# Value and gate projections of a recurrent mixing stage as three split products, with the stage's loads reordered

### What is the reference?

```python
def rwkv7_time_mix(h, mu, w_in, w0, w2, a0, a2, k_k, k_a, r_k, gn_w, gn_b, w_out):
    xx = jnp.pad(h, ((0, 0), (1, 0), (0, 0)))[:, :-1] - h
    widths = (WIDTH_A, DECAY_LORA, WIDTH_A, WIDTH_A, ICLR_LORA, WIDTH_A)
    outs = []
    off = 0
    for i, wd in enumerate(widths):
        outs.append((h + xx * mu[i]) @ w_in[:, off:off + wd])
        off += wd
    r, wdn, k, v, adn, gp = [o.astype(jnp.float32) for o in outs]
...
    kk = (k * k_k).reshape(B, T, H, N)
    kk = kk / jnp.maximum(jnp.linalg.norm(kk, axis=-1, keepdims=True), 1e-12)
    k = k * (1.0 + (a - 1.0) * k_a)
...
    _, y = lax.scan(step, S0, (r4, d4, k4, v4, kk4, b4))
...
    y = ((y - mean) * lax.rsqrt(var + GN_EPS)).reshape(B, T, D) * gn_w + gn_b
    bonus = jnp.sum(r.reshape(B, T, H, N) * k.reshape(B, T, H, N) * r_k, axis=-1, keepdims=True) * v.reshape(B, T, H, N)
    y = (y + bonus.reshape(B, T, D)) * jax.nn.silu(gp)
    return y.astype(h.dtype) @ w_out
```

### Which lines change?

The value and gate projections become split products. Their mixes get a high half on ScalarE and a low half on VectorE (`high_half`, `low_half`), their eight units of weights are cut like those of later stages, with the high halves in pages 15 to 17. The arena has one page more; the group norm's rows now live in it, and are loaded after the second half of the gate has been copied. The bonus operand moves to page 12. The three conditioning panels that stood between value and gate and behind the gate all follow the gate's weights in the stream, and their sums on VectorE move behind the inverse's first factors.

```diff
--- before.py
+++ after.py
@@ -33,7 +33,7 @@
 FF = 4 * D
 SLOT = 4096
 SLOTS = 4
-PAGES = 17
+PAGES = 18
 ADA_PANELS = 28
 MLA_SCALE = float((DV + RD) ** -0.5)
 TWO_PI = 2.0 * np.pi
@@ -122,7 +122,7 @@
         arena = sb("arena", [P, PAGES, 2048])
         cc = sb("cc", [P, NCONST])
         pc = sb("pc", [P, NPARAM])
-        gn = sb("gn", [P, 2, D])
+        gn = arena[:, 17, :].rearrange("p (a d) -> p a d", a=2)
         small = sb("small", [P, 1360])
         pos_i = sb("pos_i", [P, TB], I32)
 
@@ -200,7 +200,7 @@
         khat, bhat, xx, hT = page(5, KT), page(6, KT), page(7, KT), page(8, KT)
         mix = {"k": page(9, KT), "w": page(10, KT), "a": page(16, KT), "r": page(10, KT), "v": page(9, KT), "g": page(10, KT)}
         LW, AA, KK, EE = page(11, KT), page(12, KT), page(13, KT), page(14, KT)
-        EN, bonus_p = page(8, KT), page(16, KT)
+        EN, bonus_p = page(8, KT), page(12, KT)
         Kt, Bt = page(7, TB), page(10, TB)
         PK = arena[:, 11:13, :].rearrange("p g b -> p (g b)").rearrange("p (b h j a t) -> p b h j a t", b=TB, h=2, j=8, a=2)
         PB = arena[:, 8:10, :].rearrange("p g b -> p (g b)").rearrange("p (b h j a t) -> p b h j a t", b=TB, h=2, j=8, a=2)
@@ -280,6 +280,7 @@
         AF = page(9, 2).rearrange("p a (k t) -> p a k t", k=4)
 
         Y_PAGES, O1_PAGES, H2_PAGES, O3_PAGES = (8, 9, 8), (11, 9, 11), (11, 5, 11), (11, 5, 11)
+        V_PAGES, G_PAGES, VG_UNITS = (9, 2, 9), (10, 13, 10), (16, 17, 15)
         HKV_PAGES, HB_PAGES, MLSTM_PAGES, MLP_PAGES = (16, 15, 16), (12, 11, 12), (8, 5, 7), (8, 5, 8)
         AF_HI, AF_LO = (arena_parts[n][:, :].rearrange("p (a k t) -> p a k t", a=2, k=4) for n in (6, 9))
         RL = page(10, 2).rearrange("p a (k t) -> p a k t", k=4)
@@ -690,15 +691,14 @@
                     ins = mm(b[:, jj * T:(jj + 1) * T], con("pair_ones"), bhat[:, 2 * i + jj, :], start=True, stop=True)
                 ins.then_inc(filled(("kk_ss", i)), 1)
 
-            def project_rows(name, n, half):
-
-                project_tok((name, half), wt(panel((name, half)), 512), mix[name],
-                            wait=("mix", 8 * n) if half == 0 else None)
-                panel_used()
+            stage[0] = "rwkv"
+
+            def project_rows(name, pages, half):
+
+                split_tok((name, half), split_parts(pages), VG_UNITS, wait=(name + "_split", 0) if half == 0 else None)
 
             for half in range(2):
-                project_rows("v", 4, half)
-            ada(2)
+                project_rows("v", V_PAGES, half)
 
             pe.wait_ge(sem("bonus_p"), 1)
             b = claim("bonus")
@@ -708,7 +708,7 @@
                              start=True, stop=True)
             ins.then_inc(filled("bonus"), 1)
 
-            project_rows("g", 5, 0)
+            project_rows("g", G_PAGES, 0)
             pe.wait_ge(sem("hats"), 1)
 
             def turn(name, tile):
@@ -738,8 +738,8 @@
 
             turn("kt", lambda j: khat[:, j, :])
             turn("at", lambda j: AR[:, j, 0, :])
-            project_rows("g", 5, 1)
-            ada(1)
+            project_rows("g", G_PAGES, 1)
+            ada(3)
             turn("bt", lambda j: bhat[:, j, :])
 
             def tiles64(product, lhs, rhs):
@@ -945,7 +945,7 @@
                 if name == "k1":
                     split_blocks(name, split_parts(HKV_PAGES), (14, 1, 2, 6), "hT_b", beside_k1)
                 for half in range(2 if name != "k1" else 0):
-                    split_tok((name, half), split_parts((HKV_PAGES, HB_PAGES)[src]), (8, 10, 13))
+                    split_tok((name, half), split_parts((HKV_PAGES, HB_PAGES)[src]), (10, 13, 8))
                     if (name, half) == ("g1", 0):
                         pe.wait_ge(sem("k1_rope"), 1)
                         transposes("k1T", K1)
@@ -1409,8 +1409,6 @@
             scaled("hT_a", hT, par("norm_a"))
             act_.dma_start(cond_row, cond_d.to_broadcast([P, D])).then_inc(sem("cond_loaded"), 16)
             act(cond, par("cond"), ACT.Silu).then_inc(ac.step("cond"), 1)
-            for a in range(2):
-                act_.dma_start(gn[:, a, :], gn_d[a:a + 1, :].to_broadcast([P, D])).then_inc(sem("gn_rows"), 16)
             act_.wait_ge(sem("cond_loaded"), 16)
             act(cond_row, cond_row, ACT.Silu).then_inc(ac.step("cond"), 1)
             act_.wait_ge(sem("angles"), 1)
@@ -1429,6 +1427,15 @@
                         j = 2 * i + jj
                         act(dst[:, j, :], bank(("za", i, a))[:, jj * T:(jj + 1) * T], ACT.Sigmoid, bias=par(base)[:, j:j + 1]).then_inc(
                             ac.frees(("za", i, a)) if jj else ac.step(), 1)
+            def high_half(name, pages, ready):
+
+                value, hi = page(pages[0], KT), split_parts(pages)[0]
+                for i in range(4):
+                    act_.wait_ge(*ready(i))
+                    act(hi[:, 2 * i:2 * i + 2, :], value[:, 2 * i:2 * i + 2, :], ACT.Copy).then_inc(ac.step(name + "_hi"), 1)
+
+            high_half("v", V_PAGES, lambda i: (sem("mix"), 34 + 2 * i))
+            page_used.update({15: (sem("k_mixed"), 8), 16: finished("lora")})
             for h in range(2):
                 act_.wait_ge(sem("kkr"), 4 * h + 4)
                 act(bhat[:, 4 * h:4 * h + 4, :], KK[:, 4 * h:4 * h + 4, :], ACT.Square).then_inc(ac.step("kk_sq"), 1)
@@ -1441,6 +1448,8 @@
                         if jj == 0:
                             ins.then_inc(ac.step(), 1)
                     ins.then_inc(ac.frees(("r", half, i)), 1)
+                    if (half, i) != (0, 0):
+                        split(unit_of["v", half] + 1 - half)
             for i in range(4):
                 act_.wait_ge(*finished(("kk_ss", i)))
                 act(bhat[:, 2 * i:2 * i + 2, :], bank(("kk_ss", i))[:, :].rearrange("p (a t) -> p a t", a=2), ACT.Ln,
@@ -1457,11 +1466,16 @@
                 act(LW[:, s, :], LW[:, s, :], ACT.Exp, scale=-KAPPA).then_inc(ac.step(), 1)
                 act_.wait_ge(*ac.last)
                 act(EE[:, s, :], EE[:, s, :], ACT.Exp, scale=-KAPPA).then_inc(ac.step("exps"), 1)
+                if h == 0:
+                    split(unit_of["v", 1] + 1)
             act(F[:, :, 0:3], F[:, :, 0:3], ACT.Exp, scale=-KAPPA).then_inc(ac.step("exps"), 1)
             for half in range(2):
                 for tb in range(TB):
                     copy(Vr[:, tb, half * 512:(half + 1) * 512], ("v", half, tb))
 
+            high_half("g", G_PAGES, lambda i: (sem("ar_done"), 8))
+            split(unit_of["g", 1])
+
             def gate_half(half):
 
                 for tb in range(TB):
@@ -1476,6 +1490,8 @@
             turned("kt", Kt)
             turned("at", At)
             gate_half(1)
+            for a in range(2):
+                act_.dma_start(gn[:, a, :], gn_d[a:a + 1, :].to_broadcast([P, D])).then_inc(sem("gn_rows"), 16)
             turned("bt", Bt)
             for g in range(4):
                 copy(TI[:, g].rearrange("p j t -> p (j t)"), ("T0", g))
@@ -2011,26 +2027,44 @@
 
                 ts(mid[:, j % 2, :], AA[:, j, :], par("ka")[:, j:j + 1], one_m_ka[:, j:j + 1], ALU.mult, ALU.add).then_inc(dv.step(), 1)
                 dve.wait_ge(*dv.last)
-                tt(khat[:, j, :], khat[:, j, :], mid[:, j % 2, :], ALU.mult).then_inc(dv.step(), 1)
+                tt(khat[:, j, :], khat[:, j, :], mid[:, j % 2, :], ALU.mult).then_inc(dv.step("k_mixed"), 1)
+
+            def low_half(name, pages):
+
+                value, (hi, lo) = page(pages[0], KT), split_parts(pages)
+                for i in range(4):
+                    js = slice(2 * i, 2 * i + 2)
+                    dve.wait_ge(sem(name + "_hi"), i + 1)
+                    tt(lo[:, js, :], value[:, js, :], hi[:, js, :].bitcast(F32), ALU.subtract).then_inc(dv.step(name + "_split"), 1)
+
+            low_half("v", V_PAGES)
+            split(unit_of["v", 0])
             mixes("g", 5)
+            split(unit_of["v", 0] + 1)
             for i in range(4):
                 s = slice(2 * i, 2 * i + 2)
                 dve.wait_ge(sem("kk_root"), i + 1)
                 stt(KK[:, s, :], bhat[:, s, :], 1e12, KK[:, s, :], ALU.min, ALU.mult).then_inc(dv.step(), 1)
                 dve.wait_ge(*dv.last)
                 tt(bhat[:, s, :], KK[:, s, :], AA[:, s, :], ALU.mult).then_inc(dv.step(), 1)
+            split(unit_of["v", 1])
+            dve.wait_ge(*dv.last)
             dve.wait_ge(*evacuated(("r", 1, 1)))
             for j in range(KT):
                 ins = stt(bonus_p[:, j, :], AR[:, j, 1, :], par("rk")[:, j:j + 1], khat[:, j, :], ALU.mult, ALU.mult)
                 ins.then_inc(dv.step("bonus_p" if j == KT - 1 else None), 1)
-            dve.wait_ge(*dv.last)
+            split(unit_of["v", 1] + 1)
+            dve.wait_ge(sem("bonus_p"), 1)
             dve.wait_ge(sem("exps"), 3)
             for j in range(KT):
                 tt(AR[:, j, 1, :], AR[:, j, 1, :], EE[:, j, :], ALU.mult).then_inc(dv.step(), 1)
```

(10 more changed lines are left out.)

### What did one profiled run look like?

One profiled execution on the slowest core, in us unless ns is written; L12 is line 12 of the kernel. 1 busy time (PEld: TensorE's weight loads), 2 busy tenths in 40 slices (PEclk: granted clock), 3 DMA queues, 4 the chain that ended last, 5 costly groups with the idle time before them and its releaser, 6 DMA issues.

```text
span 1088.4 us, 19623 instructions
## 1 busy us (share of the span) xinstructions
PE 1033.8 (95%) x8482; PEld 875.8 (80%) x8482; DVE 703.3 (65%) x1178; ACT 512.2 (47%) x788; POOL 33.9 (3%) x31
## 2 busy tenths in 40 slices
PE   5999999899999999999999999999799899999997
PEld 5784679887788887877676999999589769899995
DVE  6778247737889867735576656766487856444544
ACT  3325132136554594544445545554455746544542
POOL 0000024300000100000000000000000000000000
PEclk9999999999999999999998999999899999999999
DMA  9763400522465452543365577677726464545420
GB/s 380 286 257 145 155 1 12 227 81 80 155 238 226 155 233 79 221 175 146 134 252 232 203 286 284 240 296 308 313 80 220 167 230 175 215 163 218 161 78 39
DMA packets 15222, 205.41 MB, mean 189 GB/s; under 512 B 1816, under 2 KB 1816, under 8 KB 2976
## 3 DMA queue, kind: packets, MB, share of 16 engines
q1 hardware_dynamic: 14544, 202.55, 48.7%
q10 hardware_dynamic: 592, 1.61, 0.4%
HBM read 203.10 MB, written 1.05 MB: 188 GB/s over the span
## 4 chain that ended last, share of the span: by engine, by line
PE 82%; DVE 9%; DMA 4%; ACT 3%; issue 2%; SPq 0%; DVEq 0%; ACTq 0%
PE bank L451 18%; PE bank L453 18%; PE bank L452 18%; PE bank L749 5%; PE bank L545 5%; PE bank L400 4%; DMA ring<-in_stream 3%; DVE slot_parts L1879 1%; PE bank L655 1%; PE bank L558 1%; PE bank L733 1%; DVE arena L2337 1%; PE bank L628 1%; ACT page_parts L1291 1%; PE bank L1042 1%
## 5 line engine op out<-in xcount | busy, mean ns | idle before, releaser
L451 PE MATMUL bank<-page_parts 128*128 128x512 f32 (+2 forms) x1190 | 403.8, 339 | 7.0 <-DVE page_parts L2143 2.3
L1879 DVE TENSOR_TENSOR slot_parts<-ring,page_parts 128x2048 fp32r<-128x2048 f32 (+2 forms) x113 | 253.4, 2252 | 139.7 <-ACT page_parts L1291 139.0
L1291 ACT ACTIVATE page_parts<-ring 128x2048 fp32r<-128x2048 f32 (+2 forms) x113 | 211.6, 1883 | 131.9 <-PE bank L453 76.7
L451 PEld LDWEIGHTS bank<-page_parts 128*128 128x128 f32 x1190 | 226.3, 190 | 30.9 <-issue 5.9
L453 PE MATMUL bank<-page_parts 128*128 128x512 f32 (+2 forms) x622 | 240.8, 387 | 0.0
L452 PE MATMUL bank<-slot_parts,page_parts 128*128 128x512 f32 (+2 forms) x622 | 240.7, 387 | 0.0
L452 PE MATMUL bank<-page_parts 128*128 128x256 f32 x568 | 160.7, 283 | 0.0
L453 PE MATMUL bank<-page_parts,slot_parts 128*128 128x256 f32 x568 | 160.7, 283 | 0.0
L1348 ACT ACTIVATE arena<-bank 128x512 f32<-128x512 f32 (+2 forms) x134 | 74.2, 577 | 171.6 <-PE bank L453 56.6
L453 PEld LDWEIGHTS bank<-page_parts 128*128 128x128 f32 x622 | 117.1, 188 | 23.6
L452 PEld LDWEIGHTS bank<-slot_parts,page_parts 128*128 128x128 f32 x622 | 117.3, 189 | 22.1
(11 more groups left out here) (298 smaller groups left out, 1227.4 us busy)
## 6 DMA issues: line engine op xcount, KB each, us to landing
ring<-in_stream SPq DMA_DIRECT2D x95, 2048.0 KB, 8.5
arena<-in_x SPq DMA_DIRECT2D x2, 512.0 KB, 4.2
gn<-in_gn ACTq DMA_DIRECT2D x2, 512.0 KB, 16.4
out<-arena SPq DMA_DIRECT2D x2, 512.0 KB, 2.6
cc<-in_consts SPq DMA_DIRECT2D x1, 899.0 KB, 6.4
small<-in_cond ACTq DMA_DIRECT2D x1, 512.0 KB, 11.3
pc<-in_params SPq DMA_DIRECT2D x1, 287.5 KB, 6.6
gn<-in_head_sel ACTq DMA_DIRECT2D x1, 32.0 KB
```

Of the source, the lines that this page charges most:

```text
L451: mm(out, a[0], b[0], start=start, stop=False)
L1291: act(unit_parts(n)[0], unit_values(n)[1], ACT.Copy).then_inc(ac.step("w_hi"), 1)
L1879: tt(unit_parts(n)[1], lo, hi, ALU.subtract).then_inc(dv.step("w_lo"), 1)
```

### How long did it take before?

| | |
|---|---|
| time, median of 3 | 1087.76 us (1087.67 to 1088.81) |
| profiled execution's own time | 1090.23 us |
| its span | 1088.4 us |
| granted TensorE clock, mean of the span | 0.989 |
| TensorE matmul busy | 1033.8 us (95%) |
| VectorE busy | 703.3 us (65%) |
| ScalarE busy | 512.2 us (47%) |
| DMA, mean | 189 GB/s |
| chain that ended last | PE 82%, DVE 9%, DMA 4%, ACT 3%, issue 2% |

### What was expected?

The prediction took TensorE as the limit where the change acts, its matmuls being the whole chain of waits. From 1087.8 us it took 13.3 of TensorE work and added 3 of waits: 1077.5 us, range 1074.5 to 1081.

### What happened to the run time?

Change in run time: -0.95%.

The changed kernel takes 1078.48 us (median of 4, 1075.85 to 1079.82), the kernel before beside it 1087.72 us (median of 4, 1087.18 to 1088.81). The ratio is 0.9905, 95% interval 0.9882 to 0.9928: 9.2 us faster. The profiled execution took 1079.82 us with a span of 1078.0 us; TensorE is busy for 1022.6 us of it (1033.8 before), VectorE for 726.3 (703.3 before), ScalarE for 531.2 (512.2 before). The granted clock over the span is 0.989 in both.

A forecast was written before the change was run, and what follows sets the result against it.

The forecast's parts named there:

- TensorE sheds 13.3 us: Value and gate: four half panels of 48 single-pass products at 0.217 us take 41.7 us on TensorE instead of 55.05.
- 3 us of waits for VectorE, about 1 us at each of three places: Second value panel's two cuts (ending near 95.0 and 101.1) and gate's first low quarter (near 110.9) each about 1 us late.
- Half a microsecond less in the inverse, from lighter sums: Triangular inverse: two levels lose 1.2 us sums, worth perhaps half a microsecond.
- The moved loads cost nothing: Group norm rows, needed much later, cost nothing; four more conditioning panel sums behind the inverse's start fall where VectorE waited.

### Why was the prediction right, and where two of its terms were off?

The main cause of the gain is that a half panel of value or gate takes TensorE 10.9 us as 48 single-pass products and took 13.76 us as 16 full f32 ones, on a stretch where TensorE is the whole chain. With every other part of the change in place, but one f32 product for the three, the kernel took 1090.1 us, 1.0014 of the kernel before (0.9998 to 1.0030), and its four half panels took 27.47 + 13.84 + 13.74 us, as before to the hundredth. The whole change took 0.9905. The Trainium skill, FP8 and Floating Point Precision, section TensorE Precision Notes, gives four passes through the array to a true FP32 product; by that rule, the trace agrees: 13.76 us for 64 passes is 0.215 us a pass of 512 columns.

The prediction was 1077.5 us, and 1078.5 was measured. The mechanism was as forecast; that the number came within 1 us is in part luck, since both terms of its sum were off and what it had left out fell the other way. One by one:

- *TensorE sheds 13.3 us.* Right in kind, too large by 2.0 us. The prediction took 0.217 us for a product, from 46 instructions in a window of 10 us of a later split stage. But an instruction lasts about 0.39 us and the next starts before it ends, so a window also counts those that reach over its edges; the start times are 0.228 us apart, in that stage of the kernel before (339.26, 339.49, 339.71, 339.94) as in the changed kernel. Four half panels come to 43.7 us, and the saving to 11.35.
- *3 us of waits for VectorE, about 1 us at each of three places.* None came. VectorE was sooner than laid out: the two cuts of value's second panel ended at 94.22 and 99.72 us, where the prediction had 95.0 and 101.1, and the gate's first low quarter near 107.8, where it had 110.9. Its batches are shorter than single durations added up (eight bonus products 3.26 us, not eight times 0.477). The slower pace of the products gave it more time besides. The cuts of value's second panel were ready 0.4 us ahead of TensorE. That the margin is thin was shown by leaving one product of three away: TensorE then waited 3.4 and 0.9 us for VectorE, and of 14.6 us less on TensorE about 6.3 were gained.
- *Not in the sum: the clock.* Behind the bonus products of two columns the gate's first half ran 3.3 us at the lower clock and lost 1.7 us. The Trainium skill, TensorE: Matmul & The Clock Gate, section Back-to-back issue gap, gives N / 1.2 ns to a product at the lower clock, 427 ns for 512 columns; by that rule, the trace agrees, with steps of 0.43 us.
- *Half a microsecond less in the inverse, from lighter sums* (named, but not in the sum). It went the other way: from its first product to the recursion's first, the inverse took 68.5 us before and 70.0 after.
- *The moved loads cost nothing.* The prediction said so of the norm rows; for the conditioning panels it named only the sums. Not resolved for the whole: with the conditioning panels put back alone, the kernel took 0.9908 of before, no different from 0.9905, within 3 us. But in a kernel with f32 products the new order alone cost 0.38% (0.20 to 0.57), some 4 us; its trace has 3.2 more in the inverse and 1.7 in the clock, less 0.8 by which this stretch began earlier.

So 11.35 - 1.7 - 0.1 gives the 9.54 us by which the inverse starts earlier; 1.5 are lost in it, and about 1.1 of these are back when the output projection starts (264.39 before, 255.28 after). Two errors, 2 us too much saved and 3 us too much waited, made the forecast gain 1 us too small (10.3 us in place of 11.35); the clock and the inverse took somewhat more than that, and 9.2 us were measured.

What the inverse loses goes with its gaps in issue, stretches in which TensorE stands still and the profile shows nothing that it waits for. The gaps of 0.7 us and over in it, added up from each chain, and the mean granted clock of the inverse:

| kernel | gaps, us | clock | inverse, us |
|---|---|---|---|
| before | 4.9 | 0.98 | 68.5 |
| the change | 7.1 | 0.98 | 70.0 |
| all cuts, one f32 product | 7.8 | 0.98 | 70.6 |
| new order, f32 products | 8.0 | 0.95 | 71.7 |
| split, panels put back | 8.2 | 0.98 | 71.0 |
| two products | 7.8 | 0.95 | 71.5 |

The two longest have more of the lower clock besides. The gaps fall where panels are being loaded or up to 2 us behind. Windows of the kernel before show it (us, then busy time of PE, PEld, DVE, ACT and POOL, granted clock, DMA share, GB/s):

```profile
175.00:180.00 5.00, 5.00 (x179) 5.00 (x176) 4.84 (x6) 2.38 (x4) 3.34 (x2) 1.00 0.01 3
...
195.00:200.00 5.00, 3.04 (x73) 2.90 (x71) 2.59 (x5) 0.00 (x0) 0.00 (x0) 0.80 1.00 423
```

and of the kernel after:

```profile
155.00:160.00 5.00, 2.89 (x100) 2.81 (x96) 0.00 (x0) 2.27 (x4) 3.19 (x3) 1.00 1.01 406
160.00:165.00 5.00, 5.00 (x125) 5.00 (x122) 1.29 (x2) 0.60 (x1) 1.09 (x1) 0.66 1.01 427
...
170.00:175.00 5.00, 3.78 (x131) 3.70 (x127) 3.59 (x7) 0.96 (x2) 1.25 (x1) 1.00 0.01 3
```

With full DMA engines TensorE has a gap, and at times the low clock behind it. The last row has a gap with idle ones, at 170.35 us, within about 1 us after a load had ended. The change hardly adds to what is loaded during the inverse (135 GB/s in the mean, 126 before); the loads fall at other times. Why the gaps come to 7.1 us in place of 4.9 was not settled: with the conditioning panels put back alone they came to 8.2.

The trace points to what arrives late: TensorE's own instructions. The profile of the kernel after has a DMA queue for them:

```profile
q8 instruction: 68, 1.11, 0.4%
```

These are 68 packets, 16 KB each, for TensorE's 8546 products and as many weight loads, so about 250 instructions to a packet; and 126 to 127 products, with their weight loads, stand between the first three gaps. In a quiet stretch of the inverse the packets start 3.5 to 3.7 us apart (172.62, 176.30, 180.00, 183.47 us). While the next panel is loaded the following one starts only at 190.44, lands at 191.36, and TensorE, idle since 190.22, goes on at 192.78. So it is at each of the 23 gaps in the table: the last packet before TensorE goes on had started 4.8 us or more after the one ahead of it, and TensorE goes on 1.2 to 1.6 us after it has landed, also behind the gap at 170.35 us, whose packet landed at 170.10. This agreement in 23 of 23 gaps is strong evidence, but not an experiment: no run changed the number of instructions or kept the loads out.

### What carries over to other kernels?

Where TensorE is the chain, a full f32 product of 512 columns (0.86 us) gives 0.18 us back when it is three single-pass ones (0.68 us), as long as the other engines cut the operands ahead of time: lay out their queue against TensorE's times, since here the gain stood on 0.4 us of slack. Take the pace of overlapping instructions from start times, not from the count in a window. A stage of many small matmuls (0.03 us apart here) pays for panels loaded beside it, so see where moved loads land, and look at the times of the instruction queue's packets where TensorE stands still for nothing.

### What did the runs show of the hardware?

- The low clock behind the bonus products (32 of two columns, 3.47 us) is no matter of the form of the products that follow: it came in four of the six kernels, with single-pass ones (12.65 us in place of 10.91) and with f32 ones (15.54 in place of 13.84), and stayed away in the kernel before and in the one with all cuts and f32 products. Each kernel has one profiled execution, so it may also differ between executions of one kernel. What decides was not settled.
- A single-pass product with its own weight load took 0.228 us for 512 columns, a full f32 product 0.86 us. Three of the one in place of one of the other saved 20.6%.
- Gaps of 0.7 to 3.2 us in TensorE's issue with no wait in the profile came in every kernel, in stretches where DMA was busy or up to 2 us behind. Each ended 1.2 to 1.6 us after a late packet of the instruction queue had landed.
